# The opening of layer 0: squares added by DVE, two tiles pass by pass, the second tile taken off by ACT, page scans and small tables later

## The diff under test

Seven things change, all in the first 110 us of the queues:

- The squares are added by DVE, behind each low part, not by POOL. DVE makes the low weights of chunk 1, POOL those of chunk 2.
- ACT makes the high weights of chunk 1 between the high part and the squares of x tile 0.
- u0 and u1 are made pass by pass in each k-step: high x high for both tiles, then low weights x high, and last high weights x low h. The k-step waits for ACT's high part at first, and for DVE's low part before the last pass. Both tiles end together.
- ACT copies u1 out of PSUM into `u_raw` behind its copy of the row factors; `pool_tile` multiplies that. DVE's copy from beside u1 waits for it, and PE waits for that copy ahead of u3.
- `con` and `bf_t` are fetched by SP behind x; POOL's fetch of the page numbers waits for x tile 3.
- All 16 scans follow z0 on DVE; the page product is issued behind k-step 3 of z1; the decay rows are made after m0 has been multiplied, and SP's wait for them stands two chunks later. The cast of the identity follows the page numbers.
- A mix tile's k-step waits for its own pooled tile, not for all four.

```diff
-VECTOR_LOWS = [0, 2] + [CH_AT["qg"[j // KT], 0, j % KT] for j in range(2, 2 * KT, 3)]
+VECTOR_LOWS = [0, 1] + [CH_AT["qg"[j // KT], 0, j % KT] for j in range(2, 2 * KT, 3)]
...
+            sp.dma_start(con[:, :], consts[:, 0:C_KEEP]).then_inc(ld_con, 16)
             sp.dma_start(st_t[:, :, :], state_t).then_inc(ld_st, 16)
+            sp.dma_start(bf_t[:, :], b_forget.to_broadcast([P, NH])).then_inc(ld_bf, 16)
             for n in range(2, len(CH)):
-                if n == 2 * SLOTS:
+                if n == 2 * SLOTS + 2:
                     sp.wait_ge(dve_dec, 1)
...
+            pool.wait_ge(ld_x[3], 16)
             pool.dma_start(pt_all[:, :], pages.unsqueeze(0).to_broadcast([P, PAGES])).then_inc(ld_pt, 16)
...
-            low(1)
-            for k in range(1, KT):
-                square_sum(0, k)
...
-                    act.wait_ge(pool_sq, (KT - 1) * n + k - 2)
+                    act.wait_ge((dve_sq, pool_sq)[n], k - 2)
...
-            norm_tile(0, 0)
-            high(1)
+            norm_tile(0, 0, lambda: high(1))
...
             root(0)
+            second = ("u", 0, 1)
+            wait_done(act, second)
+            nc.scalar.copy(thirds(u_raw[:, :]), half_ps(TILE[second][0])).then_inc(tile_free[TILE[second][0]], 1)
...
+            def first_tiles():
+
+                halves = [tile_start(("u", 0, j)) for j in range(2)]
+                for k in range(KT):
+                    pe.wait_ge(act_h, k + 1)
+                    c = slice(P * k, P * k + P)
+                    for j, half in enumerate(halves):
+                        if k == 0:
+                            pe.wait_ge(act_wh, j + 1)
+                        row_pass(half, w_hi[SLOT[j]][:, c], rows(h_hi, k), k == 0, False)
+                    for j, half in enumerate(halves):
+                        if k == 0:
+                            wait_low(pe, j)
+                        row_pass(half, w_lo[SLOT[j]][:, c], rows(h_hi, k), False, False)
+                    pe.wait_ge(dve_h, k + 1)
+                    for j, half in enumerate(halves):
+                        mm = row_pass(half, w_hi[SLOT[j]][:, c], rows(h_lo, k), False, k == KT - 1)
+                        if k == KT - 1:
+                            mm.then_inc(tile_done[half], 1)
...
+                elif c == ("u", 0, 3):
+                    pe.wait_ge(dve_rb, 1)
+                    row_tile(c, n, h_hi, h_lo, KT)
+                elif c == ("z", 0, 1):
+                    row_tile(c, n, h_hi, h_lo, KT, then=page_tails, after=3)
...
-                    pe.wait_ge(dve_po, 4 * g + 4)
-                    row_tile(c, n, po_hi, po_lo, 4)
+                    row_tile(c, n, po_hi, po_lo, 4, lambda k: pe.wait_ge(dve_po, 4 * g + k + 1))
...
+                if n == 0:
+                    wait_out(dve, key)
                 V.tensor_copy(r_bc[:, SEQ:T], beside(key)).then_inc(dve_rb, 1)
...
                 if (g, d) == (0, 0):
-
+                    page_decay()
                     dve.wait_ge(st_dec, 32)
...
             for k in range(KT):
                 norm_low(0, k)
+                if k == 0:
+                    low(1)
+                else:
+                    square_sum(k)
             dve.wait_ge(ld_con, 16)
-            V.tensor_copy(ident_b[:, :], ident)
-            low(2)
             norm_factor(0)
...
                     if c == ("z", 0, 0):
-                        page_decay()
+                        dve.wait_ge(ld_lp, 16)
+                        link(page_sums(0, NH))
+                        V.tensor_copy(tot[:, :], pfx[:, :, PAGE - 1]).then_inc(dve_tot, 1)
```

59 lines of the change are left out of this document (29 added, 30 removed).

## The program it belongs to

```
def rms_norm(x, g):
    xf = x.astype(F32)
    y = xf * lax.rsqrt(jnp.mean(xf * xf, axis=-1, keepdims=True) + RMS_EPS)
    return (y * g.astype(F32)).astype(x.dtype)
...
    uz = h @ w_in
    u, z = jnp.split(uz, 2, axis=-1)
    ext = jnp.concatenate([prefix.astype(u.dtype), u], axis=1)
    cs = jnp.cumsum(ext.astype(F32), axis=1)
...
        pooled = (hi - lo) / cnt - u32[..., sl]
        outs.append(jnp.einsum('btc,cd->btd', pooled, mix[g].astype(F32)))
    y = jnp.concatenate(outs, axis=-1) * scale.astype(F32)
    y = (y * jax.nn.silu(z.astype(F32))).astype(h.dtype)
    return y @ w_out, ext[:, -POOL_CTX:]
...
    lp = cl_pool[page_table].reshape(B, P, N_HEADS).astype(F32)
    c_past = lp - lax.cumsum(lp, axis=1, reverse=True)
```

## Baseline

| | us |
|---|---|
| median of 3 runs | 1069.82 |
| lowest, highest | 1067.51, 1077.72 |
| the profiled execution, device time | 1069.16 |
| its span on the slowest core (core 4) | 1067.3 |
| spans of all cores | 1058.1 to 1067.3 |
| PE busy on core 4 | 1011.0 |
| DVE, POOL, ACT busy on core 4 | 571.4, 334.9, 204.1 |

### One profiled run, no edit

One profiled execution on the slowest core, in us unless ns is written; L12 is line 12 of the kernel. 1 busy time (PEld: TensorE's weight loads), 2 busy tenths in 40 slices (PEclk: granted clock), 3 DMA queues, 4 the chain that ended last, 5 costly groups with the idle time before them and its releaser, 6 DMA issues.

```text
span 1067.3 us, 16218 instructions; the slowest of 8 cores (1058.1 to 1067.3 us)
## 1 busy us (share of the span) xinstructions
PE 1011.0 (95%) x7258; PEld 955.1 (89%) x7258; DVE 571.4 (54%) x794; ACT 204.1 (19%) x258; POOL 334.9 (31%) x185
## 2 busy tenths in 40 slices
PE   4989999999999999999999999997799999999987
PEld 4889999999999999999999999897799898884556
DVE  5797333573333694334695335859476530015675
...
DMA packets 29023, 93.29 MB, mean 87 GB/s; under 512 B 3413, under 2 KB 5749, under 8 KB 28794
## 3 DMA queue, kind: packets, MB, share of 16 engines
...
q10 hardware_dynamic: 432, 0.19, 0.1%
...
## 4 chain that ended last, share of the span: by engine, by line
PE 79%; DVE 12%; DMA 1%; issue 1%; ACT 1%; POOL 1%; DVEq 0%
PE ps L820 61%; PE ps L894 2%; PE ps L895 2%; PE ps L896 2%; PE ps L1074 2%; PE ps L849 2%; PE ps L981 2%; PE ps L958 1%; DVE pp_nm L1639 1%; DMA k_raw<-in_cache_k,k_idx 1%; DVE x L1349 1%; PE ps L1117 1%; PE ps L1082 1%; DVE hl L1241 1%; DVE po_lo L1323 1%
## 5 line engine op out<-in xcount | busy, mean ns | idle before, releaser
L564 POOL TENSOR_TENSOR w_lo<-w_raw,w_hi 128x1024 fp32r<-128x1024 f32 (+2 forms) x98 | 225.8, 2314 | 584.5 <-ACT w_hi L654 584.5
L820 PE MATMUL ps<-hl,w_hi 128*128 128x344 f32 (+1 forms) x1920 | 361.3, 324 | 21.4 <-DVE hl L1241 15.8
L820 PEld LDWEIGHTS ps<-hl,w_hi 128*128 128x128 f32 x1920 | 313.6, 190 | 33.3 <-issue 30.9
L820 PE MATMUL ps<-hl,w_lo 128*128 128x344 f32 (+1 forms) x960 | 204.9, 322 | 0.3 <-issue 0.3
L654 ACT CAST w_hi<-w_raw 128x1024 fp32r<-128x1024 f32 (+2 forms) x105 | 101.5, 974 | 457.5 <-DMA w_raw<-in_weights 457.4
L820 PEld LDWEIGHTS ps<-hl,w_lo 128*128 128x128 f32 x960 | 162.3, 190 | 0.6 <-issue 0.6
L1349 DVE TENSOR_TENSOR x<-x,ps 128x1032 f32<-128x1032 f32 x64 | 78.5, 1229 | 65.8 <-PE ps L820 65.3
L820 PE MATMUL ps<-y_hi,w_hi 128*128 128x344 f32 (+1 forms) x384 | 81.7, 321 | 3.7 <-DVE x L1349 2.2
L820 PE MATMUL ps<-y_lo,w_hi 128*128 128x344 f32 (+1 forms) x384 | 81.1, 320 | 0.0
L820 PE MATMUL ps<-y_hi,w_lo 128*128 128x344 f32 (+1 forms) x384 | 81.0, 319 | 0.0
L894 PE MATMUL ps<-w_hi,hl 128*128 128x256 f32 (+1 forms) x240 | 69.6, 290 | 7.8 <-DVE z_t L1538 7.4
...
## 6 DMA issues: line engine op xcount, KB each, us to landing
...
k_raw<-in_cache_k,k_idx POOLq DMA_INDIRECT x32, 6.1
```

The source lines that it names most:

```text
L564: nc.gpsimd.tensor_tensor(w_lo[s][:, 0:width], w_raw[s][:, 0:width], w_hi[s][:, 0:width].bitcast(F32), ALU.subtract).then_inc(pool_wl, 1)
L820: mm = nc.tensor.matmul(out, w, a[b], start=first and i == 0, stop=last and i == 2)
```

## Timing with the edit

The edit saved 1.5% of the run time.

The changed kernel takes **1055.61 us** (median of 4 runs, 1054.41 to 1056.72), the kernel before 1070.80 beside it (4 runs, 1067.51 to 1077.72). The ratio is 0.9854, with a 95% interval of 0.9816 to 0.9891: 1.1 to 1.8% faster. Forecast were 1058.5, in a range of 1054.5 to 1064.6. The direction and the range hold; the gain is 15.2 us (of 1070.80) where 11.3 were forecast (of 1069.82). The profiled execution took 1056.46.

What follows compares the result with a forecast made beforehand. The slowest core's TensorE, kept waiting by ACT and DVE, was taken as the bound. Core 4's terms sum to 11.9 us (span 1055.4); core 6, gaining 9.8, sets 1056.6, plus 1.9 outside: 1058.5 us, range 1054.5 to 1064.6.

Steps and rivals of the forecast that it cites:

- Step 1: Start: x and the second weight chunk land 1.0 us earlier, first matmul at 12.4, gain 2.5 us.
- Step 2: First two tiles: TensorE, not DVE, is the bound; they take 25.4 us, ending at 37.9 instead of 42.05.
- Steps 3 and 4: Norm sums and spread: clock stays, 5.6 us, gain 3.85; fourth tile: the 3.61 wait goes, half-clock start too, gain 1.5.
- Step 5: First gate tile: DVE frees the third tile's PSUM late, a new stall of 0.8 us.
- Step 6: Page tables moved into the second gate tile: a new stall of 1.3 us before the third gate tile.
- The slowest core: Core 6 becomes slowest: ahead in the opening, it gains 9.8 us against core 4's 11.9, span 1056.6.
- A: Rival: the two new DVE stalls do not come, or x comes 2 us earlier; 1055.4 us, chance 0.17.
- B: Rival: clock falls behind norm sums (2.8), second tile's product slower on DVE (2.2), x no earlier; 1064.5 us, chance 0.25.
- C: Rival: x no earlier and TensorE still waits for DVE in each step; 1065 to 1070 us, chance 0.08.
- D: Rival: DVE bounds the first two tiles, its low h stretched by ACT or transfers; 1083.5 us, chance 0.03.

Runs made afterwards that it cites:

- tile_by_tile: The changed kernel with the old order of the first k-steps: DVE's low part awaited first, then each tile's nine matmuls in turn; 1059.5 us, ratio 0.9868.
- squares_pool: The changed kernel with the squares of x added by POOL again and its page-number fetch at the start; 1059.6 us, ratio 0.9901.
- warm24: The changed kernel with 24 products of the tile of ones on TensorE ahead of the first tile; 1053.7 us, ratio 0.9829.
- con_front: The changed kernel with constants and bias fetched by ACT at the start again, page numbers still late; 1060.1 us, ratio 0.9894.
- scans_early: The changed kernel with scans, page product, decay rows and SP's wait in their old places; 1060.2 us, ratio 0.9931.
- mix_all: The changed kernel with each mix tile waiting for all four pooled tiles of its group, as before; 1059.9 us, two runs.
- before_con: The kernel before with only constants and bias fetched by SP behind x, page numbers still at the start; 1070.1 us, ratio 0.9988.

## Review

### Why the prediction was right, and where it was not

- **Step 1 was mis-sized.** "x and the second weight chunk land 1.0 us earlier (bounds 0 and 2)": x came 4.1 earlier on core 4, 2.2 as a mean, and the first matmul at 9.41, not 12.4. I priced ACT's transfers by their share of the engines. The runs show SP's queue slowed by a third beside all three small transfers (1.15 against 1.75 MB in 6 us, mean of the cores) and by a quarter beside ACT's two. The mean of 2.2 is the change's part, and putting the tables back takes 1.6 of it away; the rest of core 4's 4.1 is how the cores differ (x lands at 9.48 to 12.22 before, core 4 last, and at 7.61 to 9.42 after). On core 4 the norm sums are 2.7 earlier than forecast, and this makes most of the 3.75 by which the third gate tile (97.45, forecast 101.2) came earlier.
- **Step 2** held: 25.8 us, forecast 25.4; DVE needs 2.35 a step beside TensorE's 2.83, and its last pair, stretched by POOL, was covered. But the first row at full rate came 6.9 us behind the first matmul, not 5.5. The gain that I booked for not waiting for the low half is almost none (tile_by_tile).
- **Steps 3 and 4** held: 5.61 from norm sums to the rest of the third tile (5.6), clock 1.00, no wait at the fourth tile. In squares_pool and warm24 the clock fell on eight of the ten cores where a wait stood ahead of the norm sums, even of 0.17 us; where none did, it stayed, on all cores of the changed kernel. The exception are cores 0 and 1 of con_front, which fell without such a wait, from 0.81 and not from 1.00. So the waits go with the falls, but what decides on a single core is not shown.
- **Step 5** held: a stall of 0.68 (0.8) on all cores, 0.68 to 0.78.
- **Step 6** missed its stall: 1.3 forecast, none came. Totals, decay rows and round trip took 6.3 us (86.20 to 92.46), where 7.7 were copied from the kernel before; its sixteen instructions on `pfx` now take 3.2 instead of 4.3. The product of the second gate tile ends 0.34 before TensorE needs its PSUM at 97.45. So 1.4 us in the size of one term decided on a stall of 1.3. Moving the page work was worth 5.8 us of layer 0 (scans_early).
- **A term was missing.** The earlier trace rows show 1.57 us of idle time near 570, and I used that window only for the clock. It was the last group's mix tile waiting for all four pooled tiles; the change removes this wait in every group, and I costed only the first. The two waits that come back in mix_all are 0.46 and 1.61, and layer 1 is 2.8 later; the term that the sum lacked is the 1.6.
- **The slowest core.** I gave core 6 a gain of 9.8. At layer 1 every core gains 12.0 to 18.2, core 6 14.2, the mean 15.5, and the cores' spread there shrinks from 4.9 to 2.6 us: the change takes out about half of what sets the cores apart, by my reading their different landings, which no run isolates. From there to the end core 4 took 383.5 us after 378.0 before; the mean of the cores is 377.7 against 376.5, and nine other kernels with the same code there lie between 377.4 and 379.3 (the two left out, con_front and tile_by_tile with 382.2 and 382.3, had cores at a lower clock behind layer 1). I take the core's 5.5 for variation between executions; no run here isolates it, nor whether 1 us of the mean belongs to the change. This loss hides how far the sum was off: core 4's span of 1054.7 is 0.7 from its forecast of 1055.4, but its layer 0 gained 18.0 us, not 11.9, and that the two errors nearly cancel is luck.
- **Rivals.** A is nearest (its stall of step 6 and early x came true, that of step 5 did not vanish). B's clock and C did not occur; D is refuted by squares_pool.

Taken out one at a time, the parts are worth 2.6 (tables), 5.7 (squares, up to 1 of it the page numbers), 2.0 (take-off), 2.8 (mix waits), 5.8 (page work) and 0.3 us (passes) at layer 1, the first three by the undisturbed cores. Together that is 19.2 for a gain of 15.5: they lean on each other, as before_con shows, where the tables alone bring 0.8 us at the norm sums and nothing in time.
